# Two chained transformer blocks in split fp32: weight loads of 1 MB instead of two halves, and a new order of the small work in the last attention

### Which function is being tuned?

```python
def mla_mixer(h, k_nope, k_rope, v, w_in, g_qa, w_uq, g_qn, g_qr, w_out, cos, sin):
    c_q, z = jnp.split(h @ w_in, [Q_LORA_RANK], axis=-1)
    q = (rms_norm(c_q, g_qa) @ w_uq).reshape(B, S, N_HEADS, QK_NOPE_DIM + QK_ROPE_DIM)
    q_nope, q_rope = jnp.split(q, [QK_NOPE_DIM], axis=-1)
    q_nope = rms_norm(q_nope, g_qn)
    q_rope = apply_rope_2(rms_norm(q_rope, g_qr), cos[:, None, :], sin[:, None, :])
    o = causal_block_attention(q_nope, q_rope, k_nope, k_rope, v)
    y = o.reshape(B, S, ATTN_WIDTH) * jax.nn.silu(z)
    return y @ w_out
```

### Which lines change?

Each unit is loaded by one DMA of 1 MB, issued when both halves of `w_lo` two units before are made; ScalarE waits once for it. In the latents, the scores of heads 2 and 3 come ahead of the turn of the probabilities of heads 1 and 2 on TensorE. VectorE, which writes the masked scores over those probabilities, now waits until that turn has been made as well. The turn of the outputs of heads 2 and 3, and its copies to `xb_hi` and `xb_lo`, move from the end of a round to the first step of the next; the first round is peeled off the loop for it. The first two query products use a pair of banks each instead of the same pair, and the block numbers behind them shift.

```diff
-LATENT_STEPS = {0: [("scores", 0)], 1: [("turn", 0), ("scores", 1)], 2: [("weigh", 0), ("turn", 1), ("scores", 2)],
-                3: [("weigh", 1), ("turn", 2), ("scores", 3)], 4: [("weigh", 2), ("turn", 3)], 5: [("weigh", 3)]}
+LATENT_STEPS = {0: [("scores", 0)], 1: [("turn", 0), ("scores", 1)], 2: [("weigh", 0), ("scores", 2), ("turn", 1)],
+                3: [("weigh", 1), ("scores", 3), ("turn", 2)], 4: [("weigh", 2), ("turn", 3)], 5: [("weigh", 3)]}
...
             def load_unit(n0, step=0, j=0):
...
-                for i in range(2):
-                    if n0 >= 2:
-                        sp.wait_ge(lo_done, 2 * (n0 - 2) + i + 1 + 2 * step * j)
-                    cols = slice(i * HALF, (i + 1) * HALF)
-                    sp.dma_start(raw[n0 % 2][:, cols], src[:, cols]).then_inc(raw_in[n0 % 2][i], 16)
+                if n0 >= 2:
+                    sp.wait_ge(lo_done, 2 * (n0 - 2) + 2 + 2 * step * j)
+                sp.dma_start(raw[n0 % 2][:], src).then_inc(raw_in[n0 % 2], 16)
...
             for i in range(2):
-                product("uq", i, xb, units_of=1, cols=2 * QW, chunk0=CQ0, b0=UQ_BLOCK0 + 2 * i)
+                product("uq", i, xb, units_of=1, cols=2 * QW, chunk0=CQ0, b0=Z_BLOCK0 + i)
...
+                if q == 0 and before is not None:
+                    turn_outputs(3, g0 + 7, before)
...
                 if q == 5:
                     if queries:
                         turn_queries(g0 + 5, 3, j)
-                    turn_outputs(3, g0 + (7 if queries else 5), j)
+                    else:
+                        turn_outputs(3, g0 + 5, j)
...
-            with Loop(pe, 3) as j:
+            def z_uq(j, before):
...
+            z_uq(0, None)
+            with Loop(pe, 2) as j:
+                z_uq(j + 1, j)
...
+                act.wait_ge(raw_in[n0 % 2], 16 * (n0 // 2 + 1) + 8 * us * j)
                 for i in range(2):
-                    act.wait_ge(raw_in[n0 % 2][i], 16 * (n0 // 2 + 1) + 8 * us * j)
...
-                dve.wait_ge(small_done, k + 1 + 12 * j)
+                dve.wait_ge(small_done, (k + 2 if h >= 2 else k + 1) + 12 * j)
```

More of the change, by code:

```diff
@@ L103 @@
 CQ0 = 12
-OUT_BLOCKS = (Z_BLOCK0 + 6, UQ_BLOCK0 + 16, Z_BLOCK0 + 8, UQ_BLOCK0 + 18)
+OUT_BLOCKS = (Z_BLOCK0 + 8, UQ_BLOCK0 + 14, Z_BLOCK0 + 10, UQ_BLOCK0 + 16)
 assert Z_BLOCK0 % 2 == 0
-LATENT_STEPS = {0: [("scores", 0)], 1: [("turn", 0), ("scores", 1)], 2: [("weigh", 0), ("turn", 1), ("scores", 2)],
-                3: [("weigh", 1), ("turn", 2), ("scores", 3)], 4: [("weigh", 2), ("turn", 3)], 5: [("weigh", 3)]}
+LATENT_STEPS = {0: [("scores", 0)], 1: [("turn", 0), ("scores", 1)], 2: [("weigh", 0), ("scores", 2), ("turn", 1)],
+                3: [("weigh", 1), ("scores", 3), ("turn", 2)], 4: [("weigh", 2), ("turn", 3)], 5: [("weigh", 3)]}
 LATENT_USES = {part: k for k, part in enumerate(part for q in range(6) for part in LATENT_STEPS[q])}
@@ L268, in build @@
         res_normed = sem("res_normed")
-        raw_in = [[sem(f"raw_in{i}{h}") for h in range(2)] for i in range(2)]
+        raw_in = [sem(f"raw_in{i}") for i in range(2)]
         hi_done, lo_done, half_used = sem("hi_done"), sem("lo_done"), sem("half_used")
@@ L719, in _, with latent_step @@
                 pe.wait_ge(turn_free[g % 2], g // 2 + 2)
-            def latent_step(q, j, queries):
+            def latent_step(q, j, before, queries):
                 for part, h in LATENT_STEPS[q]:
@@ L727, in latent_step @@
                         if h % 2 == 0:
-                            g = g0 if h == 0 else g0 + 2
+                            g = g0 + 2 if h else g0 if before is None else g0 - 1
                             for i in range(2):
@@ L756, in turn_outputs @@
                 turn(g, tiles(ubuf, 0), 6, j)
-            with Loop(pe, 3) as j:
+            def z_uq(j, before):
                 for h in range(2):
[L760 to L763, removed]
+                    product("z_uq", None, xa, b0=Z_BLOCK0 + 2, bs=2, us=6, j=j, qs=(2 * h, 2 * h + 1), n0=3 * h,
+                            then=lambda q: latent_step(3 * h + q, j, before, True))
+                    product("z_uq", None, xb, units_of=1, cols=2 * QW, chunk0=CQ0, b0=UQ_BLOCK0 + 2 + 2 * h, bs=4, us=6,
+                            j=j, n0=3 * h + 2, then=lambda q: latent_step(3 * h + 2, j, before, True))
+            z_uq(0, None)
+            with Loop(pe, 2) as j:
+                z_uq(j + 1, j)
             for b in range(2):
                 product("out_q", b, xb, b0=OUT_BLOCKS[b], qs=range(3), n0=3 * b,
-                        then=lambda q: latent_step(3 * b + q, 3, False))
+                        then=lambda q: latent_step(3 * b + q, 3, 2, False))
             for g in (TURN0["uq"] + 22, TURN0["uq"] + 23):
@@ L1208, in copy_queries, with latent_step @@
                 copy_turned(g + 1, qr_t[:, h:h + 2, :].rearrange("p h s -> p (h s)"), RD, gs=6, j=j)
-            def latent_step(q, n0, j, queried):
+            def latent_step(q, n0, j, before, queried):
                 for part, h in LATENT_STEPS[q]:
@@ L1218, in latent_step @@
                         exponents(16 + h + 1 + 4 * j, small[:, 128:384], 256)
+                if q == 0 and before is not None:
+                    hi_of(g0 + 7, lambda cc: chunk(xb, 4 * before + 2 + cc), gs=6, j=before)
                 if q == 1:
@@ L1221, in latent_step @@
                 if q == 2 and queried:
-                    queries(UQ_BLOCK0 + 4, n0 + 2, g0 + 4, 4, 6, 6, j)
+                    queries(UQ_BLOCK0 + 2, n0 + 2, g0 + 4, 4, 6, 6, j)
                 if q == 4:
@@ L1225, in latent_step @@
                     if queried:
-                        take_gates(Z_BLOCK0, n0 + 5, (j + 1) * NB, 2, 6, j)
+                        take_gates(Z_BLOCK0 + 2, n0 + 5, (j + 1) * NB, 2, 6, j)
                 if q == 5:
@@ L1229, in latent_step @@
                         copy_queries(g0 + 5, 0, j)
-                        queries(UQ_BLOCK0 + 6, n0 + 5, g0 + 7, 4, 6, 6, j)
-                    hi_of(g0 + (7 if queried else 5), lambda cc: chunk(xb, 4 * j + 2 + cc), gs=6, j=j)
+                        queries(UQ_BLOCK0 + 4, n0 + 5, g0 + 7, 4, 6, 6, j)
+                    else:
+                        hi_of(g0 + 5, lambda cc: chunk(xb, 4 * j + 2 + cc), gs=6, j=j)
             split_hi(UNIT0["uq"] + 2)
             copy_keys(1, 3)
-            queries(UQ_BLOCK0, UNIT0["uq"], g0)
+            queries(Z_BLOCK0, UNIT0["uq"], g0)
             split_hi(UNIT0["uq"] + 3)
             copy_queries(g0, 0)
-            queries(UQ_BLOCK0 + 2, UNIT0["uq"] + 1, g0 + 2)
-            with Loop(act, 3, steps, 14) as j:
+            queries(UQ_BLOCK0, UNIT0["uq"] + 1, g0 + 2)
+            for q in range(6):
+                latent_step(q, UNIT0["z_uq"], 0, None, True)
+            with Loop(act, 2, steps, 14) as j:
                 for q in range(6):
-                    latent_step(q, UNIT0["z_uq"], j, True)
+                    latent_step(q, UNIT0["z_uq"], j + 1, j, True)
             for q in range(6):
-                latent_step(q, UNIT0["out_q"], 3, False)
+                latent_step(q, UNIT0["out_q"], 3, 2, False)
             for b in range(4):
@@ L1888, in latent_step @@
                         dve.reciprocal(stat[:, at:at + 2], stat[:, 52:54]).then_inc(probs_ready, 1)
+                if q == 0 and before is not None:
+                    lo_of(g0 + 7, xb, 4 * before + 2, HI0["o2"] + 2, gs=6, hs=2, j=before)
                 if q == 0:
@@ L1894, in latent_step @@
                     lo_of(g0 + 4, xb, 4 * j, HI0["o2"] + 1, gs=6, hs=2, j=j)
-                if q == 5:
-                    lo_of(g0 + (7 if queried else 5), xb, 4 * j + 2, HI0["o2"] + 2, gs=6, hs=2, j=j)
+                if q == 5 and not queried:
+                    lo_of(g0 + 5, xb, 4 * j + 2, HI0["o2"] + 2, gs=6, hs=2, j=j)
             split_lo(UNIT0["uq"] + 2)
@@ L1900, in _ @@
             split_lo(UNIT0["uq"] + 3)
-            with Loop(dve, 3, steps, 12) as j:
+            for q in range(6):
+                latent_step(q, UNIT0["z_uq"], 0, None, True)
+            with Loop(dve, 2, steps, 12) as j:
                 for q in range(6):
-                    latent_step(q, UNIT0["z_uq"], j, True)
+                    latent_step(q, UNIT0["z_uq"], j + 1, j, True)
             for q in range(6):
```

### What does the profiler show before the change?

One profiled execution on the slowest core, in us unless ns is written; L12 is line 12 of the kernel. 1 busy time (PEld: TensorE's weight loads), 2 busy tenths in 40 slices (PEclk: granted clock), 3 DMA queues, 4 the chain that ended last, 5 costly groups with the idle time before them and its releaser, 6 DMA issues. The chain is left out here.

```text
span 2267.9 us, 31371 instructions
## 1 busy us (share of the span) xinstructions
PE 2130.2 (94%) x9730; PEld 1751.9 (77%) x9730; DVE 1566.9 (69%) x2498; ACT 1084.6 (48%) x1627; POOL 11.3 (0%) x24
## 2 busy tenths in 40 slices
PE   6999989999999999979699999999999979999988
PEld 5888767887887878758587777888888868777766
DVE  5666667776788797876666677777866565555544
ACT  5444445443454444333534454544444365867632
POOL 0000000000000000000000000000000000000000
PEclk9999999999999999989799999999999989999999
DMA  7787787877776767647488888888865536534343
GB/s 279 283 282 244 230 278 242 275 273 264 272 254 230 252 228 242 224 168 250 146 278 284 287 281 283 283 288 295 283 220 176 195 128 235 167 130 130 111 133 127
DMA packets 143134, 523.29 MB, mean 231 GB/s; under 512 B 15920, under 2 KB 16048, under 8 KB 142032
## 3 DMA queue, kind: packets, MB, share of 16 engines
q1 hardware_dynamic: 140624, 510.66, 66.4%
q0 software_dynamic: 1888, 7.41, 0.9%
q10 hardware_dynamic: 544, 4.19, 0.5%
HBM read 518.00 MB, written 4.19 MB: 230 GB/s over the span
## 5 line engine op out<-in xcount | busy, mean ns | idle before, releaser
L792 ACT ACTIVATE w_hi<-raw 128x1024 fp32r<-128x1024 f32 (+1 forms) x704 | 732.8, 1048 | 962.3 <-PE bank L413 600.0
L1268 DVE TENSOR_TENSOR w_lo<-raw,w_hi 128x1024 fp32r<-128x1024 f32 (+1 forms) x704 | 826.9, 1206 | 189.1 <-ACT w_hi L792 188.6
L413 PE MATMUL bank<-w_hi,xa_hi 128*128 128x512 f32 x1952 | 775.1, 397 | 11.1 <-DVE w_lo L1268 7.2
L413 PE MATMUL bank<-w_lo,xa_hi 128*128 128x512 f32 x1952 | 764.1, 391 | 0.0
L413 PE MATMUL bank<-w_hi,xa_lo 128*128 128x512 f32 x1952 | 764.0, 391 | 0.0
L413 PEld LDWEIGHTS bank<-w_hi,xa_hi 128*128 128x128 f32 x1952 | 369.0, 189 | 97.6 <-DVE w_lo L1268 12.7
L413 PEld LDWEIGHTS bank<-w_hi,xa_lo 128*128 128x128 f32 x1952 | 368.8, 189 | 78.1
L413 PEld LDWEIGHTS bank<-w_lo,xa_hi 128*128 128x128 f32 x1952 | 369.0, 189 | 74.4
L413 PE MATMUL bank<-w_hi,xb_hi 128*128 128x512 f32 (+2 forms) x864 | 338.3, 392 | 13.1 <-DVE rbuf L1405 3.7
L413 PE MATMUL bank<-w_lo,xb_hi 128*128 128x512 f32 (+2 forms) x864 | 330.9, 383 | 0.0
L413 PE MATMUL bank<-w_hi,xb_lo 128*128 128x512 f32 (+2 forms) x864 | 330.6, 383 | 0.0
(11 more groups left out here) (190 smaller groups left out, 1194.0 us busy)
## 6 DMA issues: line engine op xcount, KB each, us to landing
raw<-units SPq DMA_DIRECT2D x704, 512.0 KB, 5.3
ada_raw<-ada_units SPq DMA_DIRECT2D x258, 512.0 KB, 6.8
rows<-ln_rows POOLq DMA_DIRECT2D x8, 512.0 KB, 5.1
res<-x SPq DMA_DIRECT2D x2, 1024.0 KB, 6.2
held<-res ACTq DMA_DIRECT2D x1, 2048.0 KB, 12.8
res<-held ACTq DMA_DIRECT2D x1, 2048.0 KB, 7.4
out<-res SPq DMA_DIRECT2D x4, 512.0 KB, 5.7
silu_row<-c_row POOLq DMA_DIRECT2D x1, 1024.0 KB, 8.4
```

The lines of the kernel that those rows point to most:

```text
L413: last = pe.matmul(ps[t][:, 0:cols], l, r, start=c == 0 and k == 0, stop=c == CPU * units_of - 1 and k == 2)
L792: act.activation(half_of(w_hi, n0, i), half_of(raw, n0, i), ACT.Copy).then_inc(hi_done, 1)
L1268: dve.tensor_tensor(half_of(w_lo, n0, i), half_of(raw, n0, i), half_of(w_hi, n0, i), ALU.subtract)\
```

### What were the times without the change?

| | |
|---|---|
| measured, median of 3 | 2275.22 us |
| the profiled execution | 2269.55 us, span 2267.9 us |
| TensorE (PE) busy | 2130.2 us (94%) |
| weight loads of TensorE (PEld) | 1751.9 us (77%) |
| VectorE (DVE) busy | 1566.9 us (69%) |
| ScalarE (ACT) busy | 1084.6 us (48%) |
| granted TensorE clock | 0.976 of full speed |
| moved by DMA | 523.29 MB, 231 GB/s on average |
| halves of `raw` loaded | 704 of 512 KB, 5.3 us from issue to landing (median) |
| ada pieces loaded | 258 of 512 KB, 6.8 us |

### What was expected?

TensorE, busy 2130.2 of 2267.9 us, was taken as the bound, so only its pauses could change. Sum: 2275 - 10 (latents) + 2 (loads) = 2267 us, range 2252 to 2293 us.

### Did it help?

New time over old: 0.9887, so faster.

The changed kernel takes 2244.24 us (median of 4, 2241.47 to 2245.52) against 2271.14 us for the kernel before (median of 4, 2266.26 to 2276.25): ratio 0.9887, 95% interval 0.9872 to 0.9903. It is 1.1% faster, some 27 us, where about 0.35% was forecast. The profiled execution took 2244.03 us, its span is 2242.1 us.

A forecast was written before the change was run, and what follows sets the result against it.

The forecast's parts named there:

- 10 us won in the latents: Latents, TensorE: 3.0 us less idle in each of three rounds and about 1.3 us in the last, some 10 us.
- the undivided load: Weight loads: the first half starts about 1.2 us later, the delay is mostly absorbed, 1 to 2 us lost.
- the rival: Ada piece lands 0.5 to 1 us later, costing TensorE 30 to 40 us; near 2300 us; slower by over 0.5%: 0.25.
- TensorE waited only 10.8 us for `w_lo`: Weight loads, whole run: TensorE's 10.8 us of waits for `w_lo` were taken as a sign the delay is mostly absorbed.
- the idle time of three stops: Latent round: 0.69 and 0.59 us before scores of heads 2 and 3, 1.72 us before the outputs' turn; 3.0 us won.
- The bank pairs: First query products: the second starts earlier, but TensorE then waits at the turn for the same work; nothing counted.

### Why was the prediction wrong?

**The cause of the outcome.** The kernel became some 27 us faster (2271.14 to 2244.24 us) through three parts that add up. The load of each weight unit by one DMA of 1 MB, alone, gives 8 us (ratio 0.9968, 2261.51 us against 2269.26), 7.7 us of them ahead of the latents in its trace; the scores ahead of the turn, alone, 10 us (0.9955, 2258.94 us against 2269.26), of which its trace shows 6.6 in the latents; the later turn of the outputs, alone, 10 us (0.9963, 2260.85 us against 2270.40), 9.5 in its trace. The product of the ratios is 0.9886, and that of the whole 0.9887. From the first scores of the latents to the first product behind them the whole change takes 181.1 us instead of 197.4: 16.3 us less, against 6.6 + 9.5 = 16.1 of the two parts alone. The forecast was 2267 us from a start of 2275.22: 10 us won in the latents, 2 lost by the loads. The measured time lies below its range, which began at 2252 us.

**The loads: wrong in sign.** The step that failed was that the undivided load only starts later, and that 1 to 2 us would be lost; it won 8 us. The later start is indeed dear: with two DMAs of 512 KB, both issued only when the whole unit two before was split, the kernel took 2290.61 us, 21 us more than before. I had left a price of that kind, 30 to 40 us, to the rival, by which the ada piece (512 KB of another weight, loaded for each unit by the same queue) lands 0.5 to 1 us later behind the undivided load. It landed 1.1 us sooner. What I left out is that one DMA in place of two more than pays for it: with the same late start and the same rows of 4 KB, but one DMA of 1 MB, the kernel took 2260.60 us, 30 us less. Rows of 8 KB instead of 4 KB added nothing that can be seen (2261.51 us). The rows showed where it comes from. In the kernel with two late DMAs the ada piece is issued 1.11 us after the first load and lands 6.7 us later; with one DMA it is issued 0.53 us after it and lands 5.6 us later. In the kernel before VectorE stood idle 4.57 us for one such piece while TensorE's next weights waited behind it. VectorE's waits for ada pieces in the whole run, before and after (total, times, longest, us):

```profile
DVE ada_raw L1279 <- DMA ada_raw<-ada_units: 283.1, 156, 4.9
```

```profile
DVE ada_raw L1289 <- DMA ada_raw<-ada_units: 201.3, 138, 4.4
```

With the 1 MB load alone they are 211.6 us, with two late DMAs 327.7 us. The gain also ends with the pieces. The last of them is used at 1652 us in the kernel before; for 190 us behind that, units are still loaded, but no piece. TensorE at both ends of this stretch, in the kernel before and then with the 1 MB load alone:

```profile
1650.17 1.89 PE L634 MATMUL bank<-wide,side 128*128 x8
...
1841.96 1.97 PE L431 MATMUL bank<-tab,side 128*128 128x128 f32 x8 [8.75 <-DVE side L1357]
```

```profile
1638.18 1.89 PE L632 MATMUL bank<-wide,side 128*128 x8
...
1829.91 1.97 PE L429 MATMUL bank<-tab,side 128*128 128x128 f32 x8 [8.69 <-DVE side L1355]
```

The lead is 12.0 us at both. The kernel with two late DMAs is 18.7 us behind at both (1668.83 and 1860.66 us). So the gain, and nearly all of the loss of the late start, come while an ada piece is loaded behind each unit. From there to the first turn of the queries the traces scatter by some 4 us whatever the load: 149.4 us before, 152.3 and 153.4 us with the scores and the outputs changed alone, 153.7 us with the 1 MB load alone. That is why its lead of 12.0 us is 7.7 us at the turn.

Why a landing gets 1.1 us shorter after the issue when two DMAs become one is not settled: issue, completion and the order in the queue were not taken apart. The 16 engines were busy for less time with one DMA of the same rows, 63.2% of 2261.7 us against 65.1% of 2289.6 us.

The Trainium skill, "DMA: Bandwidth & Descriptors", section "Rules for kernel authors", advises 128 partitions and at least 1 MiB for each DMA where the most bandwidth is wanted. By that rule the sign of the step comes out right, and both halves of it agree here: 2290.61 us with two DMAs of 512 KB against 2260.60 us with one of 1 MB, and 2483.74 us when the two DMAs of 512 KB took 64 partitions each instead of 128.

**What the waits for the weights hide.** I argued that TensorE waited only 10.8 us for `w_lo` in the whole run, so little could be won. But in the stage from 1128.7 to 1287.3 us of before, where its named waits for `w_lo` were 1.6 us on TensorE and 4.4 us on its weight loads, the change took off 5.5 us (158.6 to 153.1 us, from the first to the last statistics of the rows). A matmul of 512 columns is drawn 0.39 us long, yet the next one starts 0.22 to 0.24 us after it; a stop shorter than the difference leaves no idle time in the trace and counts as busy. The waits named are a lower bound.

**The latents: right in kind, too small in size.** The forecast took the idle time of three stops, 0.69 + 0.59 + 1.72 = 3.0 us a round. The rounds became 4.5 to 5.3 us shorter. Three things were missing.

- Each stop costs more than its idle time, in part by the same overlap. The weighing products of two steps on TensorE, before and after (start, us):

```profile
2062.80 0.38 PE L460 MATMUL bank<-wide,small 128*128 x2
...
2064.64 0.48 PE L734 MATMUL bank<-wide,ada_raw 128*128 x2 [0.69 <-DVE ubuf L1858]
...
2072.32 0.38 PE L460 MATMUL bank<-wide,small 128*128 x2
```

```profile
2050.02 0.38 PE L458 MATMUL bank<-wide,small 128*128 x2
...
2058.53 0.38 PE L458 MATMUL bank<-wide,small 128*128 x2
```

The step took 9.52 us with a stop of 0.69 us in it, and takes 8.51 us without it, after the whole change and with the scores alone moved: 1.01 us won. Of the 0.32 us beyond the idle time some 0.15 is the overlap, and 0.10 is the first pair of matmuls behind the stop, which takes 0.41 us to the next start instead of 0.31; the rest was not taken apart. This is also why TensorE's busy time of a round fell, from 46.29 us to 45.29 us, with the same matmuls. The Trainium skill, "Perfetto Trace Analysis", section "Tensor Engine Instruction (MATMUL, LD_WEIGHTS)", says that the end of a TensorE instruction is computed and not observed, and the trace agrees: it shows 0.69 us of the 1.01. Moving the scores alone made rounds of 48.2 us from 50.1: 1.9 us for two stops that show 1.28.
- A fourth stop, of 0.72 us in one round and 0.87 us in another, stood before the scores of head 0, waiting for VectorE's copy of the same turned outputs. The trace before had it; the sum left it out, though it named only 3.0 of the 3.7 idle us of the round.
- Behind one of the three stops of 1.72 us the clock fell. TensorE's granted clock in that stretch of before (us, then PE, PEld, DVE, ACT and POOL busy, granted clock, DMA share, GB/s):

```profile
2092.00:2094.00 2.00, 2.00 (x7) 1.61 (x6) 0.00 (x0) 1.89 (x15) 0.00 (x0) 0.60 0.74 242
```

The 24 matmuls of the product that began there start over 6.95 us (2091.38 to 2098.33), against 5.35 and 5.34 us behind the same stop in the two other rounds, where the clock stayed at full: 1.6 us. That round has no fourth stop, so it is only 0.7 us longer than the others (50.76 us). With the 1 MB load alone the clock fell in the first of the three rounds instead (0.59 from 2034 to 2036 us), so not every stop of this length brings a fall, and no run shows what decides it.

**The bank pairs: nothing, as forecast.** The first two query products use two pairs of banks, so the second no longer waits 2.2 us for ScalarE to empty the first. TensorE then waits 4.28 us at the turn of the queries instead of 1.86. From the turn of keys ahead of the query products to the first scores it is 22.29 us before (1975.43 to 1997.72) and 22.23 us after (1967.42 to 1989.65). No run had it alone, and the comparison is loose: with the old pairs the same stretch took 22.32 us in the trace of the outputs moved alone, but 23.72 and 23.85 us with the loads and the scores changed alone, where the clock fell in it.

### What carries over to other kernels?

Where a buffer is reloaded by two DMAs as its halves come free, try one DMA of the whole: the later start and the cheaper transfer are two large terms of opposite sign (21 us lost, 30 us won here), and only their difference is small. When many weight streams share one issuing queue, look at what lands behind the DMA that is changed; here the gain, and nearly all of the loss, came while such a piece was loaded. Add to each stop of TensorE in a trace what its idle time doesn't show, some 0.3 us here, and count every kind of stop in the round, not only the largest.

### What did the hardware show that was not expected?

- A load cut by partitions is dear: two DMAs of 64 partitions for each unit took 84.7% of the 16 engines' 2484.1 us, against 61.5% of 2259.0 us with one DMA of 128 partitions and the same rows of 8 KB: 1.5 times the engine time for the same bytes.
- The clock can fall behind a stop in one execution and not in another. Ahead of the first query product TensorE stands for 1.86 us in the kernel before and in the kernel with the scores alone moved, which run the same code there. The next two us, before and then with the scores moved (columns as above):

```profile
1978.00:1980.00 2.00, 2.00 (x12) 2.00 (x13) 0.45 (x4) 1.97 (x10) 0.00 (x0) 1.00 0.78 283
```

```profile
1978.00:1980.00 2.00, 2.00 (x8) 2.00 (x8) 0.64 (x4) 1.83 (x9) 0.00 (x0) 0.50 0.89 262
```

In the second the granted clock is at the lower of its two levels (0.50 of full, 1.2 GHz), and 8 matmuls run instead of 12. With the two bank pairs TensorE stopped once for 4.28 us, and the clock then fell as well:

```profile
1981.70 1.97 PE L429 MATMUL bank<-tab,rbuf 128*128 128x128 f32 x8 [4.28 <-DVE rbuf L1803]
```

```profile
1981.70:1983.70 2.00, 2.00 (x9) 1.85 (x10) 2.00 (x2) 0.69 (x1) 0.00 (x0) 0.50 0.00 0
```

The eight transposes there took 1.97 us against 1.09 us before. That is part of what gave back the 1.6 us that the earlier start of the second product had won. A single trace of each kernel can't tell a fall that the change brings from one that this execution happened to have.
- The kernels with one DMA for each unit scatter more from run to run (2251 to 2275 us and 2248 to 2269 us) than the 28 runs of the kernel before beside them (2264 to 2274 us), which was not explained. The whole change does not show it in its four runs (2241 to 2246 us).
